# The order of weight loads and of the up pass in the last two small batches of a mixture-of-experts block

## The chip, the cores and the metric

The kernel runs on one core of one Trainium2 chip. The metric is the device time of one execution in microseconds, as a median of several executions. TensorE (PE) multiplies matrices, VectorE (DVE) and ScalarE (ACT) move and transform tiles, and SyncE (SP) issues the DMA transfers that bring weights from the chip's memory.

## What is computed

One residual layer on 256 tokens of width 1024, in float32. A mixer (a state-space group and a stick-breaking attention group) comes first, then a router picks 8 of 64 experts for each token, and the experts and a shared expert are added. The part that matters here:

```python
def swiglu(h, w1, w3, w2):
    return (jax.nn.silu(h @ w1) * (h @ w3)) @ w2

def expert_block(args):
    xb, gb = args
    a = jnp.einsum('td,edf->tef', xb, e_w1)
    b = jnp.einsum('td,edf->tef', xb, e_w3)
    act = jax.nn.silu(a) * b * gb.astype(xb.dtype)[..., None]
    return jnp.einsum('tef,efd->td', act, e_w2)
...
shared = swiglu(ht, s_w1, s_w3, s_w2)
return (routed + shared).reshape(bsz, seq, d)
```

All 64 experts' weights have to be read: 2 MB for w1 and w3 of one expert (w13 below) and 1 MB for its w2.

## The kernel before

Experts are worked off in batches of four. A plain batch has 64 token slots for each expert, a small one 32. For one batch TensorE runs these steps: the up pass (token slots times w13), the combine of the batch before (its outputs times the slot matrix, four banks, which VectorE then adds to `acc`), the transposes of the batch's slot matrix (`turn_slots`, L1068), the transpose of the activated values (`turn`, L1040), the gathers of the next batch's tokens (`gather_slices`, L970), and the down pass (times w2, L1048). In a plain batch the up pass is in two halves with the combine in between. In a small batch it is one pass, `up_all` (L1023), of 64 matmuls, four at a time in the array's four groups of 32 columns. `up_all` waits for the four w13 rooms of its batch before its first matmul; in the last batch, one expert's w13 comes in two halves, and the second half is waited for in the middle.

The weights go to rooms: seven for w13 (`room13`, 0 to 3 in `ring`, 4 and 6 in `wreg`, 5 in `reg_ab`) and six for w2 (`room2`, 0 to 3 in `ring`, 4 in `side`, 5 in `wreg`). SyncE issues all of these loads on one queue, in program order, and waits for `up_done` or `down_done` where a room is still being read. A loop does this for the plain batches; `load_end` (L355) does it for the last two batches, which are small and use `END13 = ((3, 6, 4, 5), (0, 1, 2, 3))` and `END2 = ((4, 5, 0, 1), (2, 3, 4, 5))` (L54).

The program ends with a last plain batch (`plain` in `load_end`), then the first closing small batch (`end=0` in `batch`, `end` in `load_end`), then the last one (`end=1`). The combine in the batch with `end=0` also carries the shared expert's down product: 24 matmuls instead of 8. ACT copies the slot matrix before it does silu, and VectorE adds the four combined banks, copies its slot matrix, places the next batch's slots and only then multiplies the activation (`act_ready`), in both kernels.

Of the kernel before, what the change touches and what calls it, by code (L numbers as in the profile page):

```python
# [28 lines left out]
NPAIR = EB // 2  # L29
# [50 lines left out]
def build(nc, I, out):  # L80
    ctx = ExitStack()
    with ctx:
# [3 lines left out]
        def sem(name):  # L86
            return ctx.enter_context(nc.semaphore(name))
# [139 lines left out]
        two = lambda w: w.rearrange("p (a e) -> p a e", a=2)  # L227
# [65 lines left out]
        S = {n: sem(n) for n in names}  # L293
# [17 lines left out]
        def _(sp):  # L311
# [27 lines left out]
            def load13(s, e):  # L339
                sp.dma_start(room13[s], w13v[bass.ds(e, 1)].rearrange("o p w -> (o p) w")).then_inc(w13_in[s], 16)  # L340

            def load2(s, e):
                sp.dma_start(room2[s], w2v[bass.ds(e, 1)].rearrange("o p w -> (o p) w")).then_inc(w2_in[s], 16)
# [11 lines left out]
            def load_end(one, two, plain):  # L355

                end = plain + 1
                sp.wait_ge(S["up_done"], N_FIRST * NPAIR)
                load13(3, one[0])
                load13(6, one[1])  # L360
                load13(4, one[2])
                sp.wait_ge(S["up_done"], plain * NPAIR + 1)
                load13(5, one[3])
                sp.wait_ge(S["down_done"], N_FIRST * 2)
                load2(4, one[0])
                load2(5, one[1])
                load13(0, two[0])
                sp.wait_ge(S["down_done"], plain * 2 + 2)
                load2(0, one[2])
                load2(1, one[3])  # L370
                sp.wait_ge(S["up_done"], plain * NPAIR + 2)
                load13(1, two[1])
                load13(2, two[2])
                sp.wait_ge(S["up_done"], end * NPAIR + 2)
                w13 = w13v[bass.ds(two[3], 1)].rearrange("o p w -> (o p) w")
                sp.dma_start(room13[3][:, 0:2048], w13[:, 0:2048]).then_inc(S["last13_in"], 16)
                sp.dma_start(room13[3][:, 2048:4096], w13[:, 2048:4096]).then_inc(w13_in[3], 16)
                load2(2, two[0])
                load2(3, two[1])
                sp.wait_ge(S["down_done"], end * 2 + 2)  # L380
                for hf in range(2):
                    for s, e in ((4, two[2]), (5, two[3])):
                        w = slice(1024 * hf, 1024 * hf + 1024)
                        sp.dma_start(room2[s][:, w], w2v[bass.ds(e, 1)].rearrange("o p w -> (o p) w")[:, w]).then_inc(
                            S["last_in"] if hf == 0 else w2_in[s], 16)
# [283 lines left out]
        def _(pe):  # L669
# [280 lines left out]
            def list_items():  # L950

                pe.wait_ge(S["selx_ready"], 1)
                pe.wait_ge(S["pgT_evac"], 1)
                pe.wait_ge(S["rx_ready"], 1)
                for a in range(2):
                    mm(ps[4][:, RANKED * a:RANKED * a + RANKED], pgT[:, a, :], selx[0:E, :], True, False)
                    mm(ps[4][:, RANKED * a:RANKED * a + RANKED], ones_b[0:E, :], offs[0:E, :], False, True)
                    mm(ps[5][:, RANKED * a:RANKED * a + RANKED], pgT[:, 2 + a, :], selx[0:E, :])
                mm(ps[4][:, 2 * RANKED:2 * RANKED + N_SMALL], pgT[:, 4, :], selx[0:E, SMALL_AT:RANKED])
                mm(ps[5][0:1, 2 * RANKED:3 * RANKED], e_col[0:E, :], selx[0:E, :]).then_inc(S["extra_done"], 1)  # L960
# [62 lines left out]
            def up_all(it, before, loads=None, end=None):  # L1023

                li, slots = rooms_of(before, loads, AT13, HOME13, end)
                w13, arrived, count = zip(*(weights13(li[e], slots[e]) for e in range(EB)))
                for e in range(EB):
                    if end != 1 or slots[e] != 3:
                        pe.wait_ge(arrived[e], count[e])
                    else:  # L1030
                        pe.wait_ge(S["last13_in"], 16)
                for k in range(KT):
                    if k == KT // 2 and end == 1:
                        pe.wait_ge(arrived[3], count[3])
                    for e in range(EB):
                        last = mm(ps[0][32 * e:32 * e + 32, :], xTg[:, k, 32 * e:32 * e + 32],
                                  w13[e][:, k, :], k == 0, k == KT - 1)
                last.then_inc(S["up_done"], 2)
# [29 lines left out]
            def turn_slots(it, kind):  # L1068

                pe.wait_ge(S["PG_ready"], it + 1)  # L1070
                for a in range(2):
                    nc.tensor.transpose(ps[6 + a][:, 0:128], PG[:, a], ident[:, :]).then_inc(S["gt_done"], 1)  # L1072

            def combine(it, kind, shared=False):

                for a in range(2):
                    pe.wait_ge(S["y_act"], it * 2 + (a + 1))
                    pe.wait_ge(S["y_dve"], it * 2 + (a + 1))
                    for hf in range(2):
                        bank = ps[y_bank(a) + hf]  # L1080
                        if shared:
                            pe.wait_ge(S["sh_actT"], 2)
                            for j in range(2):
                                mm(bank[:, :], actT_s[a][:, j, :], sh2[:, j, 512 * hf:512 * hf + 512], j == 0, False)
                        mm(bank[:, :], PT[:, a, :], y_s[:, 0 if kind == "small" else a, 512 * hf:512 * hf + 512],
                           not shared, True).then_inc(S["comb_mm"], 1)
# [21 lines left out]
            def batch(before, kind="plain", was="plain", then="plain", shared=False, loads=None, end=None):  # L1108
                it = 0 if before is None else before + 1
                small = then == "small"  # L1110
                pe.wait_ge(S["xa"], it * 2 + 2)
                pe.wait_ge(S["xd"], it * 2 + 2)
                if end is not None:
                    combine(before, was, shared)
                    turn_slots(it, kind)
                    up_all(it, before, loads, end)
                elif kind == "small":
                    up_all(it, before, loads, end)
                    combine(before, was, shared)
                    turn_slots(it, kind)  # L1120
                else:
                    up(it, 0, before, kind, loads)
                    if before is None:
                        list_items()
                    else:
                        combine(before, was, shared)
                    turn_slots(it, kind)
                    up(it, 1, before, kind, loads)
                turn(it, 0, 2 if kind == "small" else 1)

                pe.wait_ge(S["gm_act"], it + 1)
                pe.wait_ge(S["gm_dve"], it + 1)
                if then is not None:
                    pe.wait_ge(S["P_ready"], it + 2)
                    if before is None:
                        pe.wait_ge(S["parts_ready"], 1)
                    gather_slices(0, small)
                    gather_slices(1, small)
                if kind != "small":
                    turn(it, 1)  # L1140
                if then is not None:
                    pe.wait_ge(S["xa"], it * 2 + 3)
                    gather_slices(2, small)
                    pe.wait_ge(S["xd"], it * 2 + 3)
                    gather_slices(3, small)
                if then is None:
                    pe.wait_ge(S["acc_added"], before * 4 + 4)
                    down_and_combine_last(it, before, loads)
                    return
                for a in range(1 if kind == "small" else 2):  # L1150
                    if before is None and a == 1:
                        pe.wait_ge(S["route_ready"], 1)
                    elif before is not None:
                        pe.wait_ge(S["acc_added"], before * 4 + (2 * a + 2))
                    down(it, a, before, kind, loads, end)

            count_extras()
            batch(None)
            for it in range(1, N_FIRST):
                batch(it - 1, FIRST_BATCHES[it], FIRST_BATCHES[it - 1],  # L1160
# [778 lines left out]
```

## Time and profile before

| | us |
|---|---|
| median of 3 executions | 627.67 (627.55 to 629.01) |
| the profiled execution | 629.01 |
| its span | 627.0 |
| TensorE busy in the span | 586.2 |
| mean granted TensorE clock in the span | 0.984 |

Times in the trace count from the span's start. A row of the order of time gives start, length, engine, line, operation, tiles written and read, the count of merged instructions, and in brackets the idle time of the engine ahead of the row and what ended it. Most matmuls are recorded by a helper at L671, so they are told apart by tiles and shapes: `128*32 128x512` is an up or down pass of a small batch or a down pass, `128*128 128x512` from `wreg` the shared expert's product or from `reg_d` a combine.

### The profile page before, as it was taken

The page shows a single profiled execution, that of the slowest core. Times are in us where ns is not written, and L with a number is a line of the kernel's source. Part 1 is how long each engine was busy: PE and PEld are TensorE (multiplying, and loading weights), DVE is VectorE, ACT ScalarE, POOL GpSimd, SP SyncE. Part 2 cuts the span into 40 slices and gives each one's busy share as a digit, 9 for nine tenths or more (in the row PEclk, how much of TensorE's full clock was granted, in tenths as well). Part 3 has the DMA queues.
Part 4 walks back from the last instruction along what each step waited for, and adds up shares of the span by engine and source line. Part 5 has one row for each costly group of instructions (what it writes and reads, how often), then busy time and mean ns, then how long its engine had stood idle before and what let it go on. Part 6 is the DMA issues. An engine that isn't in the chain of part 4 may idle for free.

```text
span 627.0 us, 9890 instructions
## 1 busy us (share of the span) xinstructions
PE 586.2 (93%) x3954; PEld 268.0 (43%) x3954; DVE 252.2 (40%) x674; ACT 132.8 (21%) x288; POOL 17.6 (3%) x48
## 2 busy tenths in 40 slices
PE   4999879999999998899888999999999999999975
PEld 1455456656543434434424344343434344343321
DVE  7999970447742313331304223132232223132222
ACT  3343654204221101102102022111202021110101
POOL 5000011000000000000000000000000000000000
PEclk9999999999999998999889999999999999999989
DMA  8944464985389998999999999899999999999993
GB/s 346 425 167 163 54 176 151 427 368 202 134 330 425 428 421 325 432 430 420 427 426 423 426 423 426 325 431 417 431 422 425 426 422 428 418 431 424 425 414 134
DMA packets 27100, 224.96 MB, mean 359 GB/s; under 512 B 6432, under 2 KB 6432, under 8 KB 9248
## 3 DMA queue, kind: packets, MB, share of 16 engines
q1 hardware_dynamic: 26880, 224.08, 87.3%
q8 instruction: 31, 0.51, 0.3%
q10 hardware_dynamic: 176, 0.26, 0.1%
q14 instruction: 13, 0.11, 0.0%
HBM read 222.11 MB, written 1.05 MB: 356 GB/s over the span
## 4 chain that ended last, share of the span: by engine, by line
PE 75%; DVE 13%; DMA 8%; ACT 2%; issue 1%; POOL 0%; SPq 0%; DVEq 0%; ACTq 0%
PE bank L671 72%; DMA ring<-in_e_w 5%; DVE ring L1399 5%; DMA wreg<-in_e_w 3%; DVE reg_c L1399 3%; PE bank L1045 2%; DMA ring<-in_x_turned 1%; DVE wreg L1399 1%; DVE small L1399 1%; PE bank L1072 0%; DVE ring L1405 0%; DVE reg_ab L1399 0%; DVE small L1544 0%; ACT wreg L1175 0%; DVE acc L1399 0%
## 5 line engine op out<-in xcount | busy, mean ns | idle before, releaser
L671 PE MATMUL bank<-ring,wreg 128*32 128x512 f32 (+1 forms) x1264 | 250.9, 604 | 6.9 <-DMA ring<-in_e_w 3.5
L671 PE MATMUL bank<-wreg 128*32 128x512 f32 (+4 forms) x441 | 144.6, 591 | 0.4 <-DMA ring<-in_e_w 0.3
L671 PEld LDWEIGHTS bank<-ring,wreg 128*32 128x32 f32 (+1 forms) x1264 | 71.8, 120 | 117.4 <-issue 116.4
L671 PE MATMUL bank<-wreg,reg_ab 128*128 128x512 f32 (+1 forms) x192 | 76.6, 546 | 0.0
L671 PE MATMUL bank<-reg_ab,wreg 128*64 128x512 f32 (+2 forms) x192 | 70.8, 559 | 0.9 <-DVE reg_ab L1639 0.9
L1399 DVE TENSOR_TENSOR wreg<-wreg,bank 128x256 f32<-128x256 f32 x28 | 11.8, 420 | 146.7 <-ACT wreg L1326 146.7
L1399 DVE TENSOR_TENSOR acc<-acc,bank 128x512 f32<-128x512 f32 x68 | 46.8, 688 | 58.7 <-PE bank L671 57.6
L671 PE MATMUL bank<-reg_d 128*128 128x512 f32 x136 | 63.3, 604 | 1.0 <-DVE reg_d L1838 1.0
L1175 ACT ACTIVATE reg_d<-bank 128x512 f32<-128x512 f32 (+1 forms) x46 | 22.0, 479 | 185.9 <-PE bank L1072 93.9
L671 PE MATMUL bank<-side,wreg 128*32 128x512 f32 (+1 forms) x146 | 57.1, 588 | 0.0
L671 PEld LDWEIGHTS bank<-wreg 128*32 128x32 f32 (+4 forms) x441 | 39.0, 123 | 38.5 <-issue 37.4
L671 PE MATMUL bank<-side,reg_c 128*128 128x128 bf16 x768 | 51.4, 226 | 0.6 <-ACT wreg L1175 0.5
L1838 DVE COPY reg_d<-bank 128x512 f32<-128x512 f32 x27 | 18.7, 692 | 75.7 <-PE bank L671 75.7
L671 PEld LDWEIGHTS bank<-side,reg_c 128*128 128x128 bf16 x768 | 47.7, 102 | 3.1 <-ACT wreg L1175 2.3
L671 PEld LDWEIGHTS bank<-wreg,reg_ab 128*128 128x128 f32 x192 | 33.1, 190 | 32.1 <-issue 31.7
L1326 ACT ACTIVATE wreg<-bank 128x256 f32<-128x256 f32 x28 | 10.7, 382 | 161.0 <-PE bank L671 161.0
L1402 DVE TENSOR_SCALAR wreg<-bank,first_in 128x256 f32<-128x256 f32 (+1 forms) x68 | 26.6, 432 | 40.2 <-PE bank L671 40.2
L671 PE MATMUL bank<-wreg,reg_d 128*128 128x512 f32 (+1 forms) x96 | 34.2, 513 | 8.8 <-DVE reg_d L1402 8.8
L671 PEld LDWEIGHTS bank<-reg_d 128*128 128x128 f32 x136 | 24.5, 189 | 39.0 <-issue 39.0
L671 PEld LDWEIGHTS bank<-reg_ab,wreg 128*64 128x64 f32 (+2 forms) x192 | 23.9, 139 | 24.1 <-issue 23.3
L1175 ACT ACTIVATE wreg<-bank,first_in 128x256 f32<-128x256 f32 (+1 forms) x68 | 25.9, 432 | 16.7 <-PE bank L671 16.7
L671 PEld LDWEIGHTS bank<-wreg,reg_d 128*128 128x128 f32 x96 | 16.4, 200 | 24.1 <-issue 14.8
(193 smaller groups left out, 381.3 us busy)
## 6 DMA issues: line engine op xcount, KB each, us to landing
ring<-in_e_w SPq DMA_DIRECT2D x37, 2048.0 KB, 17.6
ring<-in_e_w SPq DMA_DIRECT2D x48, 1024.0 KB, 18.6
wreg<-in_e_w SPq DMA_DIRECT2D x16, 2048.0 KB, 19.3
reg_ab<-in_e_w SPq DMA_DIRECT2D x8, 2048.0 KB, 17.9
side<-in_e_w SPq DMA_DIRECT2D x9, 1024.0 KB, 18.3
wreg<-in_e_w SPq DMA_DIRECT2D x9, 1024.0 KB, 18.5
wreg<-in_w_in SPq DMA_DIRECT2D x3, 2048.0 KB, 23.1
wreg<-in_w_out SPq DMA_DIRECT2D x1, 4096.0 KB, 14.2
```

The source lines that it names most:

```text
L671: return nc.tensor.matmul(out_, lhsT, rhs, start=start, stop=stop, **kw)
L1045: last = nc.tensor.transpose(ps[p][:, 128 * j:128 * j + 128], av[:, j, :], ident[:, :])
L1175: return nc.scalar.activation(out_, in_, ACT.Copy, scale=scale)
L1326: nc.scalar.activation(silu_o[p], ps[p][:, 0:256], ACT.Silu).then_inc(S["silu_done"], by)
L1399: return nc.vector.tensor_tensor(out_, a, b, op)
L1402: return nc.vector.tensor_scalar(out_, a, s1, s2, op0, op1)
L1838: nc.vector.tensor_copy(y_s[:, a, 512:1024], ps[y_bank(a) + 1][:, :]).then_inc(S["y_dve"], by)
```

## The change

Two things move; nothing is added or removed. In `load_end` the w2 loads of rooms 4 and 5 go ahead of the w13 load of room 5 and the wait for the last plain batch's first up pass; the w13 loads of rooms 1 and 2 go ahead of the w2 loads of rooms 0 and 1 and of the wait for the plain batch's down pass; and the w2 loads of rooms 2 and 3 go ahead of the two halves of room 3 and their wait. On TensorE, the batch with `end=0` now takes the path of the other small batches: up pass, combine, slot transposes. The last batch (`then is None`) keeps combine, slot transposes, up pass.

```diff
@@ load_end @@
                 load13(3, one[0])
                 load13(6, one[1])
                 load13(4, one[2])
-                sp.wait_ge(S["up_done"], plain * NPAIR + 1)
-                load13(5, one[3])
                 sp.wait_ge(S["down_done"], N_FIRST * 2)
                 load2(4, one[0])
                 load2(5, one[1])
+                sp.wait_ge(S["up_done"], plain * NPAIR + 1)
+                load13(5, one[3])
                 load13(0, two[0])
+                sp.wait_ge(S["up_done"], plain * NPAIR + 2)
+                load13(1, two[1])
+                load13(2, two[2])
                 sp.wait_ge(S["down_done"], plain * 2 + 2)
                 load2(0, one[2])
                 load2(1, one[3])
-                sp.wait_ge(S["up_done"], plain * NPAIR + 2)
-                load13(1, two[1])
-                load13(2, two[2])
+                load2(2, two[0])
+                load2(3, two[1])
                 sp.wait_ge(S["up_done"], end * NPAIR + 2)
...
-                load2(2, two[0])
-                load2(3, two[1])
@@ batch on TensorE @@
-                if end is not None:
+                if then is None:
                     combine(before, was, shared)
                     turn_slots(it, kind)
                     up_all(it, before, loads, end)
```

TensorE, from the last down pass of the last plain batch on. Before, the shared expert's combine (reading `wreg`, with `reg_d` for the slots' part) and the slot transposes (L1072) stand ahead of the up pass, whose first matmul waits for four w13 rooms:

```order
807 L671 MATMUL bank<-ring,wreg 32x512 x15
808 L1111 ISA
809 L671 MATMUL bank<-wreg 128x512 [waits y_dve,y_act,sh_actT,xd,xa]
...
821 L1072 MATMUL bank<-ident,side 128x128 [waits PG_ready]
822 L1072 MATMUL bank<-ident,side 128x128
823 L671 MATMUL bank<-ring,wreg 32x512 [waits w13_in4,w13_in5,w13_in6,w13_in3]
...
847 L1042 REGISTER_ALU
848 L1045 MATMUL bank<-ident,wreg 128x128 [waits act_ready]
```

Now, at the same place:

```order
807 L671 MATMUL bank<-ring,wreg 32x512 x15
808 L1111 ISA
809 L671 MATMUL bank<-ring,wreg 32x512 [waits w13_in6,w13_in4,w13_in3,w13_in5,xd,xa]
...
833 L671 MATMUL bank<-wreg 128x512 [waits sh_actT,y_dve,y_act]
...
845 L1072 MATMUL bank<-ident,side 128x128 [waits PG_ready]
846 L1072 MATMUL bank<-ident,side 128x128
847 L1042 REGISTER_ALU
848 L1045 MATMUL bank<-ident,wreg 128x128 [waits act_ready]
```

The up pass moved ahead of the combine and the slot transposes, and the activation's transpose (L1045) now follows the slot transposes at once.

SyncE, in `load_end`, from the load of w13 room 4 (`wreg`, 128x4096) on. Here 128x4096 is a w13 load and 128x2048 a w2 load or a half of room 3; `reg_ab` is w13 room 5. Before:

```order
354 L340 DMA wreg<-in_e_w 128x4096
355 L362 ISA
356 L340 ISA [waits up_done]
357 L340 DMA reg_ab<-in_e_w 128x4096
358 L343 ISA [waits down_done]
359 L343 DMA side<-in_e_w 128x2048
360 L343 ISA
361 L343 DMA wreg<-in_e_w 128x2048
362 L340 ISA
363 L340 DMA ring<-in_e_w 128x4096
```

Now:

```order
354 L340 DMA wreg<-in_e_w 128x4096
355 L343 ISA [waits down_done]
356 L343 DMA side<-in_e_w 128x2048
357 L343 ISA
358 L343 DMA wreg<-in_e_w 128x2048
359 L365 ISA
360 L340 ISA [waits up_done]
361 L340 DMA reg_ab<-in_e_w 128x4096
362 L340 ISA
363 L340 DMA ring<-in_e_w 128x4096
```

Room 5's load moved behind two w2 loads.

## Rows read from the trace of the kernel before

**Rows 1.** The page: busy time and instructions, and busy tenths in 40 slices.

```profile
PE 586.2 (93%) x3954; PEld 268.0 (43%) x3954; DVE 252.2 (40%) x674; ACT 132.8 (21%) x288; POOL 17.6 (3%) x48
...
DMA  8944464985389998999999999899999999999993
```

**Rows 2.** TensorE's matmuls in order of time: start us, length us, operation.

```profile
562.67 7.07 PE L671 MATMUL bank<-ring,wreg 128*32 128x512 f32 x64
569.67 1.98 PE L671 MATMUL bank<-wreg 128*128 128x512 f32 x4
...
580.08 0.38 PE L1072 MATMUL bank<-ident,side 128*128 128x128 f32 x2
580.39 0.62 PE L671 MATMUL bank<-ring,wreg 128*32 128x512 f32 x1
...
588.56 0.51 PE L1045 MATMUL bank<-ident,wreg 128*128 128x128 f32 x2 [1.09 <-DVE wreg L1399]
...
591.89 0.62 PE L671 MATMUL bank<-side,wreg 128*32 128x512 f32 x1
...
596.51 3.67 PE L671 MATMUL bank<-reg_d 128*128 128x512 f32 x8 [0.97 <-DVE reg_d L1838]
600.02 0.38 PE L1072 MATMUL bank<-ident,side 128*128 128x128 f32 x2
603.92 8.71 PE L671 MATMUL bank<-ring,wreg 128*32 128x512 f32 x64 [3.52 <-DMA ring<-in_e_w]
613.71 0.51 PE L1045 MATMUL bank<-ident,wreg 128*128 128x128 f32 x2 [1.09 <-DVE wreg L1399]
```

**Rows 3.** SyncE's queue in order of time: the issues of transfers from 549 us.

```profile
549.00 0.85 SPq L340 DMA_DIRECT2D wreg<-in_e_w  x2
550.12 0.33 SPq L340 DMA_DIRECT2D reg_ab<-in_e_w  x1
...
551.15 0.33 SPq L343 DMA_DIRECT2D wreg<-in_e_w  x1
...
569.94 0.85 SPq L343 DMA_DIRECT2D ring<-in_e_w  x2
...
587.66 0.33 SPq L376 DMA_DIRECT2D ring<-in_e_w  x1
588.17 0.33 SPq L377 DMA_DIRECT2D ring<-in_e_w  x1
```

**Rows 4.** DMA issues in narrow windows at 549.5, 550.1, 551.2, 587.7, 588.2: KB, us to landing.

```profile
wreg<-in_e_w SPq DMA_DIRECT2D x1, 2048.0 KB, 22.1
...
reg_ab<-in_e_w SPq DMA_DIRECT2D x1, 2048.0 KB, 26.4
...
wreg<-in_e_w SPq DMA_DIRECT2D x1, 1024.0 KB, 30.3
...
ring<-in_e_w SPq DMA_DIRECT2D x1, 1024.0 KB, 16.1
...
ring<-in_e_w SPq DMA_DIRECT2D x1, 1024.0 KB, 18.1
```

**Rows 5.** A small batch at 235 us in order of time, and TensorE's waits from 130.

```profile
235.96 0.38 PE L1072 MATMUL bank<-ident,side 128*128 128x128 f32 x2
...
238.64 0.70 PE L1045 MATMUL bank<-ident,wreg 128*128 128x128 f32 x2 [2.30 <-DVE wreg L1399]
...
243.38 0.62 PE L671 MATMUL bank<-ring,wreg 128*32 128x512 f32 x2
...
PE bank L1045 <- DVE wreg L1399: 11.4, 6, 2.3
```

**Rows 6.** Stretches: length, busy us (instructions) by engine, granted clock, DMA share, GB/s.

```profile
238.60:243.10 4.50, 4.46 (x47) 4.32 (x48) 0.61 (x2) 1.37 (x5) 0.00 (x0) 0.62 1.03 435
...
588.50:591.90 3.40, 3.29 (x51) 3.01 (x51) 0.61 (x3) 1.52 (x5) 0.00 (x0) 1.00 1.05 443
...
603.90:605.50 1.60, 1.58 (x8) 0.44 (x12) 0.00 (x0) 0.00 (x0) 0.00 (x0) 0.50 0.99 415
```

## The prediction

> **What bounds the kernel now.** I read the page first, then TensorE in order of time over the last 90 us, then SyncE's queue and the landing times of its transfers, then the same order of work where it already exists earlier in the program. Two things are full at once. TensorE is busy 93% of the span, and from the twelfth slice to the last but one the 16 DMA engines stand at 8 or 9 tenths [rows 1]. In the last stages nearly all work of TensorE stands in one row behind the other with almost no gap until 600 us, where it waits 3.52 us for a weight transfer [rows 2]. So an edit to the order of matmuls counts in full if TensorE has to wait there, and an edit to the order of loads counts as soon as a load that is needed next falls behind another one. I call the last plain batch P, the first of the two closing small batches S1 and the last one S2.
>
> The DMA queue works off its transfers in order of issue. Room 4's weights are issued at 549.5 (the second of the pair) and land 22.1 us later, at 571.6; room 5's are issued at 550.12 and land 26.4 us later, at 576.5; the 1 MB of w2 room 5 is issued at 551.15 and lands 30.3 us later, at 581.45 [rows 3, 4]. Issued within 2 us, they land 4.9 us apart for 2 MB and 2.5 us for 1 MB. The time of issue hardly matters there, since the queue is some 20 us deep; the place in the queue does. (The two w2 transfers of 1 MB between 576.5 and 581.45 account for 4.95 us.)
>
> **The SP edit.** Three loads change place. (a) The wait for P's first half and room 5's load move behind the two w2 loads of rooms 4 and 5. SyncE is not held by that wait (before, it stood ahead of room 5's load as well, and that went out at 550.12, right behind the pair issued from 549.00), so the issue slots stay where they are and only their contents change: room 5 now goes out at about 551.15, the slot that w2 room 5 had, and lands when everything up to that slot has landed: 581.45 instead of 576.5. The w2 loads land 4.9 us earlier, which nobody needs: S1's down pass comes later than both. (b) Rooms 1 and 2 are no longer behind P's down pass (they go out once its second up pass is over, ahead of the down pass that begins at 562.67, instead of behind the w2 loads from 569.94 [rows 2, 3]), but ahead of them stand the same loads as before less two w2 loads of 1 MB, so they land 4.9 us earlier; before, they had landed ahead of room 3's halves at 603.8, which S2 waited for. Worth nothing. (c) The w2 loads of rooms 2 and 3 now go ahead of room 3's two halves. Before, the halves landed at 603.8 and 606.3 (587.66 + 16.1, 588.17 + 18.1) [rows 3, 4]; with 2 MB more in front that becomes 608.7 and 611.2. The halves' time of issue is no limit in either kernel. By itself this would make S2 wait 4.9 us longer; whether it does depends on when TensorE reaches S2.
>
> **The PE edit.** S1 now runs its up pass (64 matmuls) first, then the combine of P with the shared expert (24 matmuls), then the slot turns. Before, combine and turns filled 569.67 to 580.39 and the up pass began at 580.39, when room 5 had been there for 3.9 us [rows 2]. Now TensorE reaches the up pass at 569.67, and it waits for four rooms at once: even the third of them, room 4, lands at 571.6, and room 5 at 581.45. Nothing can run meanwhile, since the instructions behind are in program order: combine, turns, all of it is queued behind the waiting matmul, and with it ACT and VectorE, which wait for the turned slots before silu and activate, and SyncE, which waits for S1's up pass to issue room 3. In the place where S2 waits for room 3, the first matmul began 0.14 us after the landing (603.92 against 587.66 + 16.12), so here 581.6. The wait is 11.9 us.
>
> From there I lay out TensorE's path with starts from [rows 2]:
>
> Up pass of S1: 7.00 us to the start of what follows at full clock (64 matmuls take 7.06, the next starts a little ahead of the modelled end). After a wait of this kind it does not run at full clock: S2's, after 3.52 us, took 8.71 where the one from 580.39 took 7.06, and the granted clock there was 0.50, the 1.2 GHz level, at its beginning [rows 2, 6]. I add 1.66, so combine starts at 590.3. The nearest bounds are none (0) and the whole pass at half clock (+7.0, 5.3 more than I take); I take the row of the same pass after the same cause.
>
> Combine with the shared expert to the slot turns: 569.67 to 580.08, 10.41, so 600.7.
>
> Turn: in the old order 8.48 us lay between slot turns (580.08) and activation turn (588.56), nearly all of it up pass; the wait seen was 1.09. In the new order, the slot turns are followed at once by the turn of the activation, which needs ACT and VectorE to copy the slots, place the next batch and activate. The small batch at 235.96 has this very order and waits 2.30 us, the turn coming 2.68 us after the slot turns; such waits of VectorE on this line sum to 11.4 us in 6 cases [rows 5]. So 603.4.
>
> Turn to down pass: 3.33 before (588.56 to 591.89, clock 1.00). In the small batch that follows this 2.30 us wait and gathers for another small batch, as S1 does, it takes 4.74 (238.64 to 243.38) at a mean clock of 0.62 [rows 5, 6]. I take 4.74; the other bound is 3.33. So 608.1; w2 rooms 0 and 1 are there by 601.1 (581.45 and 8 MB at 2.45 us each).
>
> Down pass to combine 4.62 (591.89 to 596.51, its 0.97 wait included), combine to the slot turns and on to S2's up pass 3.51 + 0.31: it can begin at 616.5. Room 3's halves landed at 608.7 and 611.2, so the old wait of 3.52 is gone, and so is the low clock behind it: 7.06, to 623.6. What follows to the end of the span is unchanged in length: 627.0 - 612.63 = 14.37. New end 638.0.
>
> The last w2 halves are issued when S1's down pass is over, at about 612 instead of 595.74. The rest of the queue is empty by about 611.2, so these 2 MB land by about 612 + 2 + 4.9 = 619 (the 2 is an estimate for the start of an empty queue: 0.5 MB of output at the end lands in 3.2 us, of which 1.2 are its bytes by the rate above). S2's down pass needs them near 625.7: hidden, with 7 us to spare.
>
> The sum by terms: wait 11.9, low clock 1.66, wait 2.30, slow gathers 1.41 come in, 17.3 in all; 1.11, 3.59 (with the start after landing) and 1.66 go, 6.4 in all. That is +10.9 to +11.0. The profiled execution took 629.01 (span 627.0 and 2.0 around it) and would become 640.0; it stands 1.34 above the median 627.67, to which I carry the difference over: **638.6**.
>
> **A rule against the order of landing.** All rows show landing in order of issue. The Trainium skill (DMA: Bandwidth & Descriptors, Queues, rings and completion order) says that data descriptors carry no barrier and that completion is not first in, first out per issuing engine. By it room 5 might land ahead of the w2 loads in front of it, and the sum would be that of the first rival below; by the rows it is the forecast.
>
> **Rivals.** First: the place in the queue does not decide, and room 5 lands at 576.5 as before. Then the wait is 7.0, everything before S2 comes 4.95 earlier (S2 at 611.6, still behind both halves as needed), and the time is 633.7. For it nothing but that both loads go out within 1.5 us; against it four landings in strict order.
>
> Second, faster: the up pass finds its rooms and covers ACT and VectorE. Without any wait at 569.67 the path gives 576.67, 587.1, 589.8, 594.5, 599.1 and S2's up pass at 602.9, ending at 610.0 if room 3's halves come by 603 and 606.5. Against 612.63 this gains 2.6: 625.1. It decides at a wait of 2.6 us at 569.67, so room 5 would have to land before 572.3, and the halves no later than before. Room 4 alone lands at 571.6, with room 5's 2 MB not begun; the queue would have to be 9 us ahead of this trace, while executions of the kernel before differ by 1.5.
>
> Third, no change within 0.3%: the same, with a wait of 1 to 4 us. Fourth, slower still: the whole up pass at half clock after 11.9 us of idle, 643.9.
>
> The two price choices on the clock, each refused, give 637.0 (no slow stretch in the up pass) and 637.2 (none in the gathers), both 635.6.
>
> **How the numbers follow.** The forecast with its clock variants has 0.75, the first rival 0.10, the slow one 0.06, faster 0.05, within 0.3% 0.04. A measurement of this kernel tells 0.3%, 1.9 us, from no change. The range goes from the first rival, 633.5, to 641.0: the forecast plus the 1.5 us by which executions differ, plus 0.9. Slower by over 0.3%: 0.75 + 0.10 + 0.06 = 0.91.
>
> **What would show it.** In the changed trace: TensorE idle from 569.7 for about 12 us in front of a matmul that reads a w13 room, released by DMA into reg_ab; that load landing 30 us after its issue; a 2.30 us wait before the turn near 603; gathers of 4.7 us; no DMA wait before S2's up pass. It would be wrong if room 5 landed before 576, or if S2 still waited for room 3.

## The result and the profile after

| | before | changed |
|---|---|---|
| median | 628.00 (4 executions, 627.55 to 629.01) | 637.96 (4 executions, 636.74 to 639.39) |
| profiled execution | 629.01 | 636.57 |
| its span | 627.0 | 634.6 |
| TensorE busy in the span | 586.2 | 585.4 |

The changed kernel takes 1.0157 times as long, with a 95% interval of 1.0132 to 1.0182: 10.0 us more by the medians. TensorE's busy time is the same to within a microsecond, so the time went into waiting.

The page of the changed kernel, to be read against [rows 1]: busy time, and busy tenths of the DMA engines in 40 slices.

```profile
PE 585.4 (92%) x3954; PEld 268.5 (42%) x3954; DVE 251.9 (40%) x674; ACT 132.7 (21%) x288; POOL 17.6 (3%) x48
...
DMA  8944464975499998999999999999999999999962
```

TensorE's matmuls of the changed kernel in order of time (start us, length us), the same stretch as [rows 2]:

```profile
560.09 7.08 PE L671 MATMUL bank<-ring,wreg 128*32 128x512 f32 x64
578.83 1.03 PE L671 MATMUL bank<-ring,wreg 128*32 128x512 f32 x1 [11.66 <-DMA reg_ab<-in_e_w]
...
588.26 1.98 PE L671 MATMUL bank<-wreg 128*128 128x512 f32 x4
...
598.66 0.38 PE L1072 MATMUL bank<-ident,side 128*128 128x128 f32 x2
601.35 0.50 PE L1045 MATMUL bank<-ident,wreg 128*128 128x128 f32 x2 [2.30 <-DVE wreg L1399]
601.69 3.06 PE L671 MATMUL bank<-side,reg_c 128*128 128x128 bf16 x48
...
609.30 3.67 PE L671 MATMUL bank<-reg_d 128*128 128x512 f32 x8 [0.97 <-DVE reg_d L1838]
612.80 0.38 PE L1072 MATMUL bank<-ident,side 128*128 128x128 f32 x2
613.12 7.07 PE L671 MATMUL bank<-ring,wreg 128*32 128x512 f32 x64
621.28 0.50 PE L1045 MATMUL bank<-ident,wreg 128*128 128x128 f32 x2 [1.09 <-DVE wreg L1399]
```

P's down pass ends at 567.17, and TensorE stands still for 11.66 us until a load into `reg_ab`, room 5, has landed. The up pass from 578.83 then takes 9.43 us to the combine, which now begins at 588.26; the slot transposes and the turn are 2.69 us apart with a wait of 2.30. S2's up pass at 613.12 waits for no DMA and takes 7.07 us, where [rows 2] had 3.52 us of waiting and 8.71. P's down pass began 2.6 us earlier in this execution (560.09 against 562.67). The change doesn't touch what stands ahead of it: a small batch near 320 us, for one, waited 1.1 us for weights here and 2.5 us before. I therefore measure the tail, from 7.00 us after the start of P's down pass (where the next matmul can start) to the end of the span. It is 57.3 us before (627.0 - 569.67) and 67.5 us now (634.6 - 567.09): 10.2 us more, which agrees with the medians.

The landing times of the changed kernel (narrow windows at 547, 547.9, 548.5, 588.6, 608.6 and 610.2; KB, us from issue to landing), to be read against [rows 4], and SyncE's queue against [rows 3]:

```profile
wreg<-in_e_w SPq DMA_DIRECT2D x1, 2048.0 KB, 22.0
...
wreg<-in_e_w SPq DMA_DIRECT2D x1, 1024.0 KB, 26.0
...
reg_ab<-in_e_w SPq DMA_DIRECT2D x1, 2048.0 KB, 30.3
...
ring<-in_e_w SPq DMA_DIRECT2D x1, 1024.0 KB, 17.3
...
side<-in_e_w SPq DMA_DIRECT2D x1, 512.0 KB, 3.2
...
wreg<-in_e_w SPq DMA_DIRECT2D x1, 512.0 KB, 7.2
```

```profile
547.81 0.33 SPq L343 DMA_DIRECT2D wreg<-in_e_w  x1
548.42 0.33 SPq L340 DMA_DIRECT2D reg_ab<-in_e_w  x1
548.94 8.83 SPq L340 DMA_DIRECT2D ring<-in_e_w  x3
...
588.52 0.33 SPq L378 DMA_DIRECT2D ring<-in_e_w  x1
...
608.52 0.33 SPq L384 DMA_DIRECT2D side<-in_e_w  x1
```

Room 5 lands at 548.42 + 30.3 = 578.7, and the first matmul that reads it starts at 578.83. Before, it landed 26.4 us after its issue; now the third slot behind rooms 3, 6 and 4 is its place. w2 room 5 ahead of it lands at 573.8, and nobody reads it before 604. The last w2 loads, issued from 608.52, land in 3 to 7 us: the queue had run empty, as the stretches of the changed kernel show (length, busy us by engine, granted clock, DMA share, GB/s):

```profile
567.20:578.80 11.60, 0.00 (x0) 0.01 (x1) 0.69 (x1) 0.60 (x1) 0.00 (x0) 0.63 1.01 428
578.83:582.00 3.17, 3.17 (x16) 0.86 (x20) 0.00 (x0) 0.00 (x0) 0.00 (x0) 0.50 0.99 424
582.00:584.60 2.60, 2.60 (x20) 0.71 (x16) 0.00 (x0) 0.00 (x0) 0.00 (x0) 0.66 0.99 422
584.60:588.20 3.60, 3.60 (x36) 0.93 (x28) 0.00 (x0) 0.00 (x0) 0.00 (x0) 1.00 1.01 423
...
601.35:604.60 3.25, 3.20 (x50) 3.00 (x50) 0.61 (x2) 1.43 (x5) 0.00 (x0) 1.00 1.01 421
...
607.00:609.00 2.00, 1.32 (x16) 0.13 (x4) 0.54 (x1) 0.55 (x1) 0.00 (x0) 1.00 0.05 20
```

While TensorE waits, the DMA engines are full (share 1.01, 428 GB/s): the transfers are not slow, others are in front of the one that is needed. The granted clock is at 0.50, the 1.2 GHz level, when the pass starts, and comes back within the second stretch. From 607 to 609 the DMA engines are all but idle (0.05), because the last loads wait for a down pass that is itself late.

### The profile page after: what moved, and what is told of

Same layout as the page of the kernel before. It is cut to its first block, busy times and chain, and to the rows that moved or that the text cites. A ratio compares the mean times of both kernels' runs of the same rounds, so it can differ in the third digit from the quotient of the medians.

```text
span 634.6 us, 9890 instructions
## 1 busy us (share of the span) xinstructions
PE 585.4 (92%) x3954; PEld 268.5 (42%) x3954; DVE 251.9 (40%) x674; ACT 132.7 (21%) x288; POOL 17.6 (3%) x48
## 3 DMA queue, kind: packets, MB, share of 16 engines
HBM read 222.11 MB, written 1.05 MB: 352 GB/s over the span
## 4 chain that ended last, share of the span: by engine, by line
PE 71%; DVE 13%; DMA 10%; issue 2%; ACT 2%; SPq 1%; POOL 0%; DVEq 0%; ACTq 0%
PE bank L671 68%; DMA reg_ab<-in_e_w 5%; DVE ring L1399 5%; DVE reg_c L1399 3%; DMA wreg<-in_e_w 2%; DMA ring<-in_e_w 2%; PE bank L1045 2%; DMA ring<-in_x_turned 1%; DVE wreg L1399 1%; SPq L389 1%; DVE small L1399 1%; PE bank L1072 0%; DVE ring L1405 0%; DVE side L1399 0%; SPq L343 0%
## 5 line engine op out<-in xcount | busy, mean ns | idle before, releaser
L671 PE MATMUL bank<-ring,wreg 128*32 128x512 f32 (+1 forms) x1264 | 250.0, 596 | 13.6 <-DMA reg_ab<-in_e_w 11.7
L671 PE MATMUL bank<-reg_ab,wreg 128*64 128x512 f32 (+2 forms) x192 | 73.2, 573 | 0.9 <-DVE reg_ab L1639 0.9
L671 PE MATMUL bank<-reg_d 128*128 128x512 f32 x136 | 63.3, 604 | 1.0 <-DVE reg_d L1838 1.0
L671 PE MATMUL bank<-side,reg_c 128*128 128x128 bf16 x768 | 52.9, 230 | 0.5 <-ACT wreg L1175 0.3
L671 PEld LDWEIGHTS bank<-side,reg_c 128*128 128x128 bf16 x768 | 49.3, 104 | 2.9 <-ACT wreg L1175 1.9
```

Of the source, the lines that this page charges most:

```text
L671: return nc.tensor.matmul(out_, lhsT, rhs, start=start, stop=stop, **kw)
```

## The experiments

The theory: the place of a load in the one queue decides when it lands, room 5 lost 2 MB of places, and S1's up pass was moved to a point where it needs room 5 some 10 us sooner, with nothing left to do meanwhile. Rivals: TensorE's order costs all and the loads nothing; the loads alone; or the other moved loads have a part.

### The loads alone

```diff
 # the changed kernel, with TensorE's old order
-                if then is None:
+                if end is not None:
                     combine(before, was, shared)
```

> Only the order of the loads is changed; the batch S1 keeps combine, slot turns, up pass. Theory (place in the DMA queue decides the landing): S1's up pass, reached about 10.7 us after P's down pass, finds room 5 about 1 us late, and S2's up pass finds room 3's first half 4.9 us later than before, behind 2 MB more: a wait of 8 us instead of 3.5 there, and 4 to 6 us more in all, 632 to 634. Rival (the place does not matter, only the order of TensorE does): no change, 628.

Measured: 634.19 median (633.03 to 639.12) against 628.12, ratio 1.0131 (1.0084 to 1.0178). TensorE's rows of this run, the start of S1's up pass and, in the second row, of S1's down pass (it reads `side`, w2 room 4):

```profile
579.86 0.59 PE L671 MATMUL bank<-ring,wreg 128*32 128x512 f32 x1 [1.27 <-DMA reg_ab<-in_e_w]
...
599.52 1.03 PE L671 MATMUL bank<-side,wreg 128*32 128x512 f32 x1 [8.10 <-DMA ring<-in_e_w]
```

The tail is 63.3 us (631.1 - 567.80), 6.0 above the kernel before, so the loads alone do cost what I expected, a little above the range. But the place is another one. The wait at S1's up pass is the expected one (1.27 us); the 8.10 us are not at S2's up pass, but at S1's down pass, which waits for a w2 load in `ring`, of room 0 or 1. Those two loads now stand behind rooms 1 and 2, 4 MB. SyncE's queue and landing of the second of the four w2 loads in this run:

```profile
568.06 1.88 SPq L343 DMA_DIRECT2D ring<-in_e_w  x4
...
ring<-in_e_w SPq DMA_DIRECT2D x1, 1024.0 KB, 30.8
```

Issued at 568.6, it lands at 599.4, and the down pass starts at 599.52. S2's up pass, reached at 609.6, then finds everything. My theory of this run had looked at two of the three moves and not at this one, so two more runs took the moves apart. The down pass behind the wait also runs slowly at first: the granted clock from 599.52 to 602 is 0.50.

### The moves of loads one by one, with TensorE's old order

First without the move of rooms 1 and 2 (the other two moves stay), then that move alone:

```diff
 # the loads of the changed kernel, TensorE's old order
+                sp.wait_ge(S["down_done"], plain * 2 + 2)
+                load2(0, one[2])
+                load2(1, one[3])
                 sp.wait_ge(S["up_done"], plain * NPAIR + 2)
                 load13(1, two[1])
                 load13(2, two[2])
-                sp.wait_ge(S["down_done"], plain * 2 + 2)
-                load2(0, one[2])
-                load2(1, one[3])
```

> TensorE's old order with two of the three moves of loads: room 5 behind the w2 loads of rooms 4 and 5, and the w2 loads of rooms 2 and 3 ahead of room 3's halves; the w2 loads of rooms 0 and 1 stay ahead of rooms 1 and 2. Theory, as changed by the run with all loads moved (whose 8.1 us wait was at S1's down pass, for w2 room 1): no wait at S1's down pass, about 1.3 us at S1's up pass, and now S2's up pass waits 7 to 8 us for room 3: 632 to 634. Rival (only the move of rooms 1 and 2 costs in the old order): 628 to 629.

```diff
 # the kernel before
-                sp.wait_ge(S["down_done"], plain * 2 + 2)
-                load2(0, one[2])
-                load2(1, one[3])
                 sp.wait_ge(S["up_done"], plain * NPAIR + 2)
                 load13(1, two[1])
                 load13(2, two[2])
+                sp.wait_ge(S["down_done"], plain * 2 + 2)
+                load2(0, one[2])
+                load2(1, one[3])
```

> The kernel before with rooms 1 and 2 ahead of the w2 loads of rooms 0 and 1, the other loads and TensorE as before. Theory: w2 room 1 lands 9.8 us later, so S1's down pass waits about 8 us; S2's up pass then has no wait: 632 to 634.5. Rival (that move is worth nothing, as the prediction had it for the changed order): 628.

Measured: 633.72 (632.40 to 634.94), ratio 1.0107 (1.0083 to 1.0130), and 633.76 (632.36 to 634.54), ratio 1.0096 (1.0070 to 1.0122), both against 627.93. The first run's S2 up pass, and the second's S1 down pass:

```profile
606.05 9.96 PE L671 MATMUL bank<-ring,wreg 128*32 128x512 f32 x64 [7.13 <-DMA ring<-in_e_w]
```

```profile
599.58 1.03 PE L671 MATMUL bank<-side,wreg 128*32 128x512 f32 x1 [9.53 <-DMA ring<-in_e_w]
```

Each place shows the wait that its own 2 or 4 MB explain: 7.1 us at S2's up pass, 9.5 us at S1's down pass. Either run costs about 5.8 us, and all moves together (634.19) hardly more: a TensorE that has waited at S1's down pass finds S2's weights landed. The first of the two runs still holds room 5's move, with a wait of 1.33 us at S1's up pass, so what the w2 loads' move costs by itself was not measured.

### The up pass first, alone

```diff
 # the kernel before, with TensorE's new order
-                if end is not None:
+                if then is None:
                     combine(before, was, shared)
```

> Only TensorE's order is changed (up pass of S1 ahead of the combine); loads as before. Theory: room 5 lands 4.9 us earlier than in the changed kernel, so the wait at S1's up pass is about 7 us instead of 11.7, the 2.30 us wait before the turn is there as well, no wait at S2: 4.5 to 6 us more than before, 632.5 to 634. Rival (TensorE's order costs all, the loads nothing): as the changed kernel, 638.

Measured: 631.83 (631.07 to 633.84), ratio 1.0078 (1.0049 to 1.0107). The start of S1's up pass in this run:

```profile
574.41 1.03 PE L671 MATMUL bank<-ring,wreg 128*32 128x512 f32 x1 [6.83 <-DMA reg_ab<-in_e_w]
```

The wait is 6.83 us, 4.8 less than in the changed kernel, which is the 2 MB that stand ahead of room 5 there. The median is 0.7 below my range; the tail, 61.6 us (629.1 - 567.51), is 4.3 above the kernel before. The rival that gave all to TensorE's order, 638, is out.

### Room 5 back in its place

```diff
 # the changed kernel
                 load13(4, one[2])
+                sp.wait_ge(S["up_done"], plain * NPAIR + 1)
+                load13(5, one[3])
                 sp.wait_ge(S["down_done"], N_FIRST * 2)
                 load2(4, one[0])
                 load2(5, one[1])
-                sp.wait_ge(S["up_done"], plain * NPAIR + 1)
-                load13(5, one[3])
                 load13(0, two[0])
```

> The changed kernel with room 5's load put back ahead of the two w2 loads; the other two moves of loads stay. Theory: the wait at S1's up pass falls from 11.7 to about 7 us, and nothing else is late, so 4 to 5 us less than the changed kernel, 633 to 634, the same as with up first alone. Rival (the moves of rooms 1 and 2 and of w2 rooms 2 and 3 cost something): 635 to 638.

Measured: 632.48 (8 executions, 629.12 to 634.74), ratio 1.0073 (1.0043 to 1.0104). In its trace:

```profile
574.25 1.03 PE L671 MATMUL bank<-ring,wreg 128*32 128x512 f32 x1 [6.76 <-DMA reg_ab<-in_e_w]
```

The same wait as with the up pass first alone, and a tail of 61.7 us against 61.6. The median is 0.5 below my range, and 0.65 above that of the up pass first alone, which lies within the spread of both. So of the three moves of loads, room 5's carries the difference between 632 and 638, and the other two together cost nothing measurable behind the late up pass. It is close for one of them: w2 room 1, the second of four loads issued from 567.68, goes out at 568.20, takes 30.6 us in this trace and lands at 598.8, and S1's down pass starts at 599.14.

### The w2 loads of rooms 2 and 3 back behind room 3

```diff
 # the changed kernel
                 load2(1, one[3])
-                load2(2, two[0])
-                load2(3, two[1])
                 sp.wait_ge(S["up_done"], end * NPAIR + 2)
...
+                load2(2, two[0])
+                load2(3, two[1])
                 sp.wait_ge(S["down_done"], end * 2 + 2)
```

> The changed kernel with the w2 loads of rooms 2 and 3 put back behind room 3's halves. Theory: S2's up pass has no wait for room 3 in the changed kernel, so that move is worth nothing there: 637 to 639, wait of about 11.7 us at S1 as before. Rival (that move costs its 4.9 us): 633.

Measured: 638.56 (635.87 to 639.44), ratio 1.0179 (1.0153 to 1.0205), a wait of 11.83 us at S1's up pass. That move costs nothing in the changed kernel, though with TensorE's old order it is part of a 7.1 us wait at S2. Once S1's up pass is 10 us late, its down pass and S2 no longer wait for weights. The 6 us of the loads alone and the 4 us of the up pass alone sum to the 10 of the whole, but not place by place: the waits at S1's down pass and at S2 vanish, and the one at S1's up pass grows from 6.8 to 11.7.

### The same two orders with little to load

```diff
 # both the kernel before and the changed one
-                load13(3, one[0])
-                load13(6, one[1])
-                load13(4, one[2])
+                part13(3, one[0])
+                part13(6, one[1])
+                part13(4, one[2])
...
-                load13(5, one[3])
+                part13(5, one[3])
...
+            def part13(s, e):
+                sp.dma_start(room13[s][:, 0:512], w13v[bass.ds(e, 1)].rearrange("o p w -> (o p) w")[:, 0:512]).then_inc(w13_in[s], 16)
```

> The kernel before with S1's four w13 loads cut to an eighth (512 of 4096 words a partition; the rest of the rooms keeps older weights, so S1's values are not the reference's). 7 MB less stand in the queue, 17 us of it. Theory: the only DMA wait of the tail (3.5 us at S2's up pass) and the 1.66 us of half clock behind it go, and no other: 622 to 624. Rival (something else holds S2): 628.

> The changed kernel with the same four loads cut to an eighth, to be compared with the light form of the kernel before. Theory: room 5 lands ahead of S1's up pass, the 11.7 us wait is gone, and what is left of the change is the wait before the turn, 2.30 instead of 1.09: 1 to 3 us above the light kernel before, 623.5 to 626.5. So the up pass ahead of the combine brings nothing even with all weights there. Rival (up first pays once the weights are there, as the covered wait of ACT and VectorE): 1 us below the light kernel before.

Measured: 622.72 (621.51 to 625.65) for the old order and 624.04 (623.10 to 624.37) for the new one. S1's turn in the old order, and then the slot transposes, the turn and the gathers in the new one (line numbers are 3 higher, by the lines added):

```profile
585.81 0.50 PE L1048 MATMUL bank<-ident,wreg 128*128 128x128 f32 x2 [1.10 <-DVE wreg L1402]
```

```profile
584.96 0.38 PE L1075 MATMUL bank<-ident,side 128*128 128x128 f32 x2
587.65 0.57 PE L1048 MATMUL bank<-ident,wreg 128*128 128x128 f32 x2 [2.30 <-DVE wreg L1402]
588.01 4.45 PE L674 MATMUL bank<-side,reg_c 128*128 128x128 bf16 x48
```

No DMA wait is left in either tail. The new order is then 1.3 us slower by the medians, with ranges that overlap, and 2.5 us by the two tails (52.2 and 54.7 us), where the parts are the wait before the turn, 1.2 (2.30 instead of 1.10), and the slower gathers, 1.4 (4.45 instead of 3.06). The first part belongs to the order; the slow gathers come in some executions only (3.06 in five of the eight traces with this order), so what the order costs by itself is nearer to the 1.3 of the medians. So no gain shows even with the weights there: the new order leaves the slot copies, the placing and the activation without matmuls to hide behind. The 2.6 us of gain that the prediction priced came in its sum from S2's DMA wait going away while S1 does not wait; neither run has that case, since here the old order has no wait at S2 either.

### TensorE kept busy during the wait

```diff
 # the changed kernel, in up_all ahead of the waits
+                if end == 0:
+                    for _ in range(23):
+                        mm(ps[0][0:32, :], xTg[:, 0, 0:32], sh2[:, 0, 0:512])
```

> The changed kernel with 23 matmuls without use (128x32 by 128x512, about 0.43 us each, written to the bank that the up pass then overwrites) ahead of S1's wait for its rooms, so TensorE is busy for 9.8 of the 11.7 us. Theory (the half clock in S1's up pass follows from the idle time): the pass takes 7.1 instead of 9.4 us, 2.3 us less: 635 to 636.5. Rival (half clock whatever TensorE does while it waits): 638 or more.

Measured: 643.34, ratio 1.0243 (1.0211 to 1.0275). I had sized the filling wrongly: I took 0.43 us, which is the spacing of the matmuls that the trace records, for that of the calls in the program. Each float32 call is recorded as two matmuls and takes 0.85 us, so 23 calls run for some 19.5 us, to about 586.4, where the wait had ended near 579. The up pass behind them did run at full clock (1.00 from 586.5 to 593.5). The total says nothing on the clock, so it was repeated with 12, beside the changed kernel.

> The changed kernel with 12 such filling matmuls instead of 23 ahead of S1's wait for its rooms: alone on the array each took 0.85 us, so 12 fill 10.2 of the 11.7 us. Theory (the half clock in S1's up pass follows from the idle time): the pass takes about 7.1 instead of 9.4 us, and the time is 2.3 us below the changed kernel of this call, about 635 to 636. Rival (half clock whatever TensorE does while it waits, or the filling costs as much as it gives): no difference from it, 638.

> The changed kernel once more, for the comparison with the filled one on the same chip: 638, wait of 11.7 us at S1's up pass and 9.4 us for the pass, with 5.8 us of it at half clock; 3.06 or 4.47 us for the 48 gathers behind the 2.30 us wait, either being possible by the small batches earlier in the program.

Measured: 635.54 (634.20 to 640.40) filled, 638.20 (635.73 to 642.98) as changed: 2.7 us by the medians, though the ranges overlap. Rows of the filled run in order of time (the first is the filling, 24 recorded matmuls for 12 calls), a stretch of its up pass, and then two rows of the changed kernel beside it:

```profile
568.52 10.46 PE L671 MATMUL bank<-wreg 128*32 128x512 f32 x24
580.68 0.59 PE L671 MATMUL bank<-ring,wreg 128*32 128x512 f32 x1 [1.69 <-DMA reg_ab<-in_e_w]
...
587.68 1.98 PE L671 MATMUL bank<-wreg 128*128 128x512 f32 x4
...
580.68:584.00 3.32, 3.32 (x32) 1.25 (x36) 0.00 (x0) 0.00 (x0) 0.00 (x0) 1.00 1.01 429
```

```profile
578.78 1.03 PE L671 MATMUL bank<-ring,wreg 128*32 128x512 f32 x1 [11.90 <-DMA reg_ab<-in_e_w]
...
588.56 1.98 PE L671 MATMUL bank<-wreg 128*128 128x512 f32 x4
```

The pass takes 7.00 us (580.68 to 587.68) at a granted clock of 1.00, and in the changed kernel beside it 9.78 (578.78 to 588.56). The medians' 2.7 us would be this alone; in these two traces the 48 gathers differ as well (3.06 filled, 4.32 as changed), but they came out at 3.06 in other traces without filling too. So the half clock follows from TensorE's idling. The slowed passes of the two traces of the changed kernel are 2.4 and 2.8 us longer than 7.00; as the kernel before had 1.66 of the kind at S2, the change adds 0.8 to 1.1.

### A try for something faster

```diff
 # the kernel before: room 2 in two halves, the second behind room 3's first
-                load13(2, two[2])
+                w13 = w13v[bass.ds(two[2], 1)].rearrange("o p w -> (o p) w")
+                sp.dma_start(room13[2][:, 0:2048], w13[:, 0:2048]).then_inc(S["last13_in"], 16)
                 sp.wait_ge(S["up_done"], end * NPAIR + 2)
...
+                sp.dma_start(room13[2][:, 2048:4096], w13[:, 2048:4096]).then_inc(w13_in[2], 16)
...
```

> The kernel before with room 2 loaded in two halves for S2, its second half behind room 3's first, and S2's up pass waiting for first halves only at its start. Theory: the first halves land 2.5 us earlier, the wait at S2 falls from 3.5 to about 1 us and may cost no clock; but S2's down pass then meets the last w2 halves, whose landing does not move, so little of it reaches the end: 626.5 to 628. Rival (S2's up pass alone sets the end): 624 to 625.

Measured: 628.27 (12 executions) against 628.27, ratio 1.0002 (0.9976 to 1.0028). TensorE's rows of S2, up pass in two halves and then down pass:

```profile
598.81 3.64 PE L673 MATMUL bank<-ring,wreg 128*32 128x512 f32 x32 [1.05 <-DMA ring<-in_e_w]
603.68 3.64 PE L673 MATMUL bank<-ring,wreg 128*32 128x512 f32 x32 [1.23 <-DMA ring<-in_e_w]
...
611.20 0.87 PE L673 MATMUL bank<-ring,wreg 128*32 128x512 f32 x2 [2.30 <-DMA wreg<-in_e_w]
```

S2's up pass waits 1.05 and 1.23 us instead of 3.52, at full clock, and the down pass gives it back with a new wait of 2.30 us for the last w2 halves, and a granted clock of 0.54 behind it (611.2 to 614.6). Here, with the queue full until 611 (DMA share 0.95 from 607.5), an earlier start of S2 meets the last bytes.

## Why the prediction was right

The time, 637.96, is 0.6 below the 638.6 forecast and within the range. The mechanism is the forecast one: its largest term, the wait for room 5 behind two w2 loads, was there and fell by 4.8 us when the loads were put back. That the sum came so close is in part luck, as two smaller terms missed in opposite directions.

- The wait for room 5: 11.9 forecast, 11.66 measured (11.74 from 567.09, as the forecast counts it). Room 5's landing in the third slot, 30.3 us after an issue, came as the rows said; both experiments that give it its old place cut the wait to 6.8 (the first rival had 7.0).
- The wait before the turn: 2.30 in both. The small batch at 235 us was the right row.
- S2 without a DMA wait: borne out; room 3's halves landed at 605.8 and 608.2, S2 began at 613.12.
- The half clock in S1's up pass was under-sized. Forecast 1.66, measured 9.43 - 7.00 = 2.43. I took the cost behind a 3.5 us wait for that behind 11.7 us; the clock was still at 0.50 in the first 3.2 us of the pass and at 0.66 over the next 2.6. The length of the wait doesn't set that cost: the same pass lost 1.96 behind 11.83 us and 2.78 behind 11.90, and S2's lost 2.9 behind 7.13. What sets it stays open.
- The slow gathers did not come in this execution: forecast 4.74 from turn to down pass, measured 3.33 (601.35 to 604.68), at clock 1.00. They came in three of the eight traces with this order (4.45, 4.47 and 4.32 for the 48 gathers; 3.06 in the others), so the term was a chance of some 4 in 10 and I had set it as certain. The two misses are of opposite sign: 10.97 - 0.19 + 0.77 - 1.41 = 10.14, against 10.2 measured in the tail.
- The moves of rooms 1 and 2 and of w2 rooms 2 and 3 were forecast to cost nothing here, and no cost shows (the runs with room 5 back and with the w2 loads back). But the reason given for the first was half of it: I called it worth nothing because rooms 1 and 2 are early anyway, and said of w2 rooms 0 and 1, which fall behind them, only that they are there by 601.1. With the old order this is a wait of 9.5 us; in the changed kernel the second of them lands at 598.4, and S1's down pass, itself late, starts at 604.68.
- The queue was forecast to empty at about 611, just ahead of the last issues at 612. Those went out at 608.5, and the DMA engines were already all but idle from 607. It was hidden, as forecast, since S2's down pass needed them after 622.
- The four loads from w13 room 4 on landed in the order of their issue: 568.8, 571.3, 573.8 and, room 5, 578.7. The prediction took the sentence of the Trainium skill (DMA: Bandwidth & Descriptors, Queues, rings and completion order) that completion is not first in, first out per issuing engine as a rule by which room 5 might land early. That was too wide a reading. The same section says that each DMA engine consumes its descriptors in ring order and that a semaphore increment lands only after every earlier write from that engine, and its case of overtaking is a copy on one ring behind a copy on 16. Here all the engines were full (share 1.01) and the trace agrees with that narrower rule.
- The second rival, a gain if the up pass found its rooms, fell by its condition: the wait was 11.66 us and not under 2.6. With the rooms filled early, the new order was 1.3 us slower by the medians than the old order given the same loads.

## What to carry to other kernels

Where the DMA queue is full, as here, a load's landing is set by its place in the queue more than by the time of its issue: moving a load earlier in program order moves it only if something ahead of it leaves, and moving two small ones ahead of a needed one delays that by their bytes (2 MB, 4.8 us here). Before a pass that needs fresh weights is put ahead of one that needs none, look up when the last of its weights lands. And a wait costs more than its length: half clock came behind it, 1.3 to 2.9 us here behind waits of 6.8 to 11.9.

## What the runs showed of the hardware that was not expected

A float32 matmul call of 32 columns by 128x512 is recorded as two matmuls, and takes 0.85 us when issued alone, one behind the other into the same 32 rows of one bank (24 recorded matmuls, 0.43 us apart, for 12 calls, at a granted clock of 1.00). The up pass, whose 64 recorded matmuls are 32 calls, issues four calls at a time to the four groups, and its 8 such sets take 7.00 us, 0.87 us each. So one call alone costs as much as four to the four groups. And the same 2.30 us wait was followed by a low clock in some executions and not in others: at the first small batch (near 239 us), whose instructions are the same in all fourteen traces, the 48 gathers took 4.3 to 4.5 us in three (granted clock 0.61 to 0.63) and 3.06 or 3.07 in the other eleven (1.00 in the runs with the loads alone, with room 5 back, and with only rooms 1 and 2 moved). What decides between the two stays open.
